# The attention sink as a column of the probabilities, and another order of the turns around the queries

## The chip, the cores and the metric

One Trainium2 chip, all 8 of its cores. Each core computes 256 of the 2048 tokens, with 130 tokens ahead of them that it computes again (128 for the attention window, 2 for the convolution); the cores don't talk to each other. The time is that of the slowest core in microseconds on the device, as the median of several runs of the whole program. A profile is one execution of it, and its rows count from the first instruction of the core.

## The reference, cut to what matters

One decoder layer: sliding-window attention with ALiBi and a learned sink for each head, a layer norm, and a gated convolution FFN with an embedding added. The change is in the attention alone. There are 16 query heads of 64 values on 2 key heads, and each query sees 128 keys back, itself among them:

```python
logits = scores - slopes * dist
logits = jnp.where(valid, logits, -jnp.inf)
m = jnp.maximum(jnp.max(logits, axis=-1, keepdims=True), sink)
pexp = jnp.exp(logits - m)
denom = jnp.sum(pexp, axis=-1, keepdims=True) + jnp.exp(sink - m)
probs = pexp / denom
out = probs @ v
```

So the sink counts in the maximum and in the sum, but no value belongs to it.

## The kernel before, in words

**Arithmetic.** Every product of the projections is taken in three matmuls of parts: each operand is split in a high part (a rounded copy, made by ScalarE) and a low part (what is left, a subtraction on VectorE or GpSimd). In the profile TensorE is PE, VectorE DVE, ScalarE ACT, GpSimd POOL. A weight of 128 x 1024 goes from HBM to a buffer `raw`, is copied by ACT to `w..h`, and DVE or POOL make `w..l` from both; six such pairs of buffers go round. PE may start on a weight when its low part is there (`low_done`).

**The work.** The list ORDER (L46) sets the order of the weights: keys, values and query 0 come with the tokens; then queries 1 to 7, the embedding, the output projection, the gate, and the FFN (up, up, down, 22 times), which takes most of the time. Heads are taken in pairs, one of each key head; pair j has query j. All engines have their orders written out by hand, and semaphores with constant counts between them; each engine works strictly in its own order, so an instruction that waits holds all behind it.

**Attention, for a pair j.** PE makes `project_q(j)` (24 matmuls, L362); DVE's `add_q` (L971) scales and adds the bias, ACT's `q_high` (L760) copies the high part, DVE's `low_q` (L976) subtracts. PE's `scores(j)` go to two banks of PSUM, 2 blocks of 128 queries by 2 heads, each against 256 keys. DVE's `logits(j)` (L980) adds the distances, writes the 256 values to `prob` and takes the minimum against the sink, `negm`. ACT's `exps(j)` (L764) takes the exponential of each row in place and sums it into `den`. PE's `turn_prob(j)` (L441) transposes them in 8 pieces of 128 x 128 (it waits for the logits of the pair and for the exps of each block), and `prob_out(j)` of ACT (L789) and of DVE (L1006) copy one block each out of PSUM. PE's `weigh_v(j)` (L446) multiplies with the values. For two pairs together DVE's `sum_sink` (L992) adds sink and minimum, ACT's `exp_sink` (L778) takes its exponential, DVE's `inverse` (L999) adds it to `den` and inverts, POOL's `spread_rden` (L1319) repeats the result along 64 columns, PE's `turn_rden` (L462) transposes that, ACT's `rden_out` (L772) copies it, and DVE's `divide_o` (L1013) multiplies. `o_high` and `low_o` split the result for the output projection.

**The passes.** PE's loop at L663, ACT's at L831 and DVE's at L1062 take two pairs at a time: j = 0, 2 and 4 (PAIRS is 8). While the softmax of pairs j and j + 1 runs on DVE and ACT, PE projects queries j + 2 and j + 3. The pairs 6 and 7 follow behind the loops, with the embedding's product in place of queries. In the pass j = 4 the order differs: query 7 is projected as a whole ahead of the turns.

**The halo.** The two tokens ahead of a core's own (for the convolution) need attention as well: 16 rows of all heads together. In the pass j = 4 ACT's `halo_queries(0)`, `(1)` (L823) gather their queries from `qh` and `ql` once query 7 is split; PE's `halo_scores` (L476) follow; DVE's `halo_logits` (L1047) and `halo_sink` (L1055), ACT's `halo_exps` (L782), and PE's `halo_turn_prob` (L486) between `scores(6)` and `scores(7)`.

Of the kernel before, what the change touches and what calls it, by code (L numbers as in the profile page):

```python
# [35 lines left out]
HR = HALO * PAIRS  # L36
ALPHA = 2.0 ** 0.25
# [58 lines left out]
def build(nc, first_in, pT_in, w_q, w_o, w_ple, w_gate, w_up, w_down, columns, tables, halo_tables, sinks,  # L96
# [4 lines left out]
    with ExitStack() as ctx:  # L101
# [16 lines left out]
        def share(*tensors):  # L118
# [19 lines left out]
        rdenT, prob1, probT1 = front[:, 0:4, TOK:FIRST_W], front[:, 4:8, 0:2 * P], front[:, 0:4, 0:KV * P]  # L138
# [9 lines left out]
        prob0, probT0, y = share([("prob0", [P, TB * KV, 2 * P], F32), ("probT0", [P, 2 * TB, KV * P], F32)],  # L148
# [18 lines left out]
        negm, esum, esink, den = (new(n, [P, 2, TB, KV]) for n in ("negm", "esum", "esink", "den"))  # L167
        rden, rden_b = new("rden", [P, 2, TB, KV]), new("rden_b", [P, 2, TB, KV, HD])
        hprob, hprobT, hprobT_first = new("hprob", [P, KV, HK]), new("hprobT", [P, KV, HR]), new("hprobT_first", [P, KV, HR])
        hqs = [new(f"hq{part}", [P, P], F32R) for part in ("h", "l")]  # L170
        ho = new("ho", [P, KV * HD])
        hsink, hm, hbias, hsmx, hesink, hden, hrden = (
            new(n, [P, KV]) for n in ("hsink", "hm", "hbias", "hsmx", "hesink", "hden", "hrden"))
# [28 lines left out]
        esum_ok = sem("esum_ok")  # L202
        esink_ok, prob_turned, probT_ok = sem("esink_ok"), sem("prob_turned"), [sem("probT_ok0"), sem("probT_ok1")]
# [109 lines left out]
        def _(pe):  # L313
# [349 lines left out]
            for j in range(0, PAIRS - 2, 2):  # L663
                scores(j)
                if j == 0:
                    pe.wait_ge(q_lo, 1)
                    pe.wait_ge(w_hi, UNIT["q", 2] + 1 - EARLY)
                    q_terms(2, 0, Q2_AHEAD, 0)
                    turn_v()
                scores(j + 1)  # L670
                if j == 0:
                    pe.wait_ge(q2_lo, 1)
                    q_terms(2, 0, Q2_AHEAD, 1)
                project_q(j + 2, 0 if j else Q2_AHEAD, KT)
                project_q(j + 3, 0, KT // 2)
                if j == PAIRS - 4:
                    project_q(j + 3, KT // 2, KT)
                turn_prob(j)
                turn_prob(j + 1)
                if j == PAIRS - 4:  # L680
                    halo_scores()
                else:
                    project_q(j + 3, KT // 2, KT)
                turn_rden(j // 2)
                for i in (j, j + 1):
                    weigh_v(i)
# [51 lines left out]
        def _(sc):  # L738
# [24 lines left out]

            def exps(j, first=0, end=TB):  # L764
                for b in range(first, end):
                    for h in range(KV):
                        sc.wait_ge(logits_ok, (j * TB + b) * KV + h + 1)
                        last = sc.activation(prob[j % 2][:, b * KV + h, :], prob[j % 2][:, b * KV + h, :], ACT.Exp, scale=-1.0,
                                             bias=negm[:, j % 2, b, h:h + 1], accum_out=den[:, j % 2, b, h:h + 1])
                    last.then_inc(exps_ok, 1)  # L770
# [7 lines left out]
            def exp_sink(group):  # L778
                sc.wait_ge(esum_ok, group + 1)
                sc.activation(esink[:, :, :, :], esum[:, :, :, :], ACT.Exp).then_inc(esink_ok, 1)  # L780

            def halo_exps():  # L782
                sc.wait_ge(h_max, 1)
                for h in range(KV):
                    sc.activation(hprob[0:HR, h, :], hprob[0:HR, h, :], ACT.Exp, scale=hal[0:HR, H_SLOPE + h:H_SLOPE + h + 1],
                                  bias=hbias[0:HR, h:h + 1], accum_out=hden[0:HR, h:h + 1])
                sc.activation(hesink[0:HR, :], hsmx[0:HR, :], ACT.Exp).then_inc(h_exp, 1)
# [21 lines left out]
            sc.activation(hesink[0:HR, :], ones[0:HR, 0:KV], ACT.Exp)  # L809
# [21 lines left out]
            for j in range(0, PAIRS - 2, 2):  # L831
                exps(j)
                exps(j + 1)
                exp_sink(j // 2)
                q_high(j + 2)
                if j == PAIRS - 4:
                    high("o", 0)
                    q_high(j + 3)
                    halo_queries(0)
                    halo_queries(1)  # L840
                prob_out(j)
                prob_out(j + 1)
                if j + 4 < PAIRS:
# [7 lines left out]
                if j == PAIRS - 6:  # L851
                    high("p", 0)
                if j == PAIRS - 4:
                    halo_exps()
                for i in (j, j + 1):
                    o_high(i)
            exps(PAIRS - 2)
            exps(PAIRS - 1)
            exp_sink(PAIRS // 2 - 1)
# [86 lines left out]
        def _(ve):  # L946
# [33 lines left out]
            def logits(j, first=0, end=TB):  # L980
# [4 lines left out]
                for b in range(first, end):  # L985
                    for h in range(KV):
                        ve.tensor_tensor_reduce(prob[j % 2][:, b * KV + h, :], bank[B_S[j % 2][h]][:, b * 2 * P:(b + 1) * 2 * P],
# [4 lines left out]
            def sum_sink(group):  # L992

                own()
                sinks_of = sink_b[:, :, 2 * group:2 * group + 2].rearrange("p h s -> p s h")
                ve.tensor_tensor(esum[:, :, :, :], negm[:, :, :, :], sinks_of.unsqueeze(2).to_broadcast([P, 2, TB, KV]),
                                 ALU.add).then_inc(esum_ok, 1)

            def inverse(group):  # L999
                ve.wait_ge(exps_ok, 2 * TB * (group + 1))  # L1000
                ve.wait_ge(esink_ok, group + 1)
                ve.tensor_tensor(den[:, :, :, :], den[:, :, :, :], esink[:, :, :, :], ALU.add)
                own()
# [36 lines left out]
            ve.tensor_scalar(nsink_b[:, :, :], sink_b[:, :, :], -1.0, None, ALU.mult)  # L1040
            ve.tensor_tensor(hsink[0:HR, :], hal[0:HR, H_SINK:H_SINK + KV], hal[0:HR, H_INV:H_INV + KV], ALU.mult)
# [5 lines left out]
            def halo_logits():  # L1047
                ve.wait_ge(h_qk, 1)
                for h in range(KV):
                    last = ve.tensor_tensor_reduce(hprob[0:HR, h, :], bank[B_HS[h]][0:HR, 0:HK],  # L1050
                                                   hal[0:HR, H_DIST:H_DIST + HK], 1.0, hsink[0:HR, h:h + 1],
# [3 lines left out]
            def halo_sink():  # L1055
                own()
                ve.scalar_tensor_tensor(hbias[0:HR, :], hm[0:HR, :], -1.0, hal[0:HR, H_SLOPE:H_SLOPE + KV],
                                        ALU.mult, ALU.mult)
                own()
                ve.tensor_tensor(hsmx[0:HR, :], hal[0:HR, H_SINK:H_SINK + KV], hbias[0:HR, :], ALU.add).then_inc(h_max, 1)  # L1060

            for j in range(0, PAIRS - 2, 2):  # L1062
# [29 lines left out]
            sum_sink(PAIRS // 2 - 1)  # L1092
# [368 lines left out]
```

## Time and profile before

| | |
|---|---|
| time, median of 3 runs | 320.32 us (320.06 to 320.68) |
| the profiled execution, first to last instruction | 318.5 us on the slowest of 8 cores (317.7 to 318.5) |
| its own time | not among the times; by the median some 1.8 us lie around the span |
| busy: PE, DVE, ACT, POOL | 307.4, 204.3, 182.9, 180.9 us |
| granted clock of PE, mean of a core | 0.993 to 0.998 |
| chain that ended last | PE 88%, DMA 4%, SP's queue 3%, DVE 1%, POOL 1%, ACT 1% |
| first pass, scores(2), scores(4), scores(6) start | from about 21.4, 34.8, 46.4, 58.9 us |
| output projection starts | 69.4 us |
| FFN | from about 106 to 311 us |

Rows of a timeline have the start, the duration, the engine, the line, the operation, what it writes and reads by the program's names, and how many instructions were merged; a bracket at the end tells how long the engine stood idle before it and what released it. `front` is the second buffer of the probabilities, `prob` the first, so a pair with an odd number shows as `front`. The ends of matmuls are modelled, so starts are what is compared.

### The profile page before, as it was taken

What the parts mean: (1) busy time and instruction counts of PE and PEld (TensorE: products, weight loads), DVE (VectorE), ACT (ScalarE), POOL (GpSimd) and SP (SyncE); (2) the same over time, 40 slices, a digit from 0 to 9 for tenths busy, and PEclk for the clock granted to TensorE, in tenths of its full rate; (3) what the DMA queues carried; (4) which work ended last, traced back from release to release, by engine and by line L of the source; (5) the groups of instructions that cost most, each with busy time, mean ns of one, the idle gap of its engine ahead of it and who ended that gap; (6) DMA issues with size and microseconds to landing.
All of it is one profiled execution on the core that took longest, in us unless ns stands there. A gap on an engine that the chain in (4) does not pass through costs nothing.

```text
span 318.5 us, 5870 instructions; the slowest of 8 cores (317.7 to 318.5 us)
## 1 busy us (share of the span) xinstructions
PE 307.4 (97%) x2225; PEld 283.1 (89%) x2225; DVE 204.3 (64%) x392; ACT 182.9 (57%) x329; POOL 180.9 (57%) x98
## 2 busy tenths in 40 slices
PE   7999999999998999999999999999999999999991
PEld 7898999779996888999999999999999999999980
DVE  2677767869966556355477766666666666663465
ACT  4649887886316539885555555555555555555400
POOL 1024757009820567999997556666555556598510
PEclk9999999999999999999999999999999999999997
DMA  7999716206493486455646766666665665654003
GB/s 186 285 334 311 239 52 198 68 3 192 120 286 130 125 272 185 158 186 200 198 146 192 203 191 200 198 200 198 196 177 165 198 194 170 176 179 137 0 4 130
DMA packets 16332, 55.57 MB, mean 174 GB/s; under 512 B 1952, under 2 KB 2096, under 8 KB 16304
## 3 DMA queue, kind: packets, MB, share of 16 engines
q1 hardware_dynamic: 16304, 55.19, 57.0%
q8 instruction: 18, 0.29, 0.4%
q14 instruction: 10, 0.08, 0.1%
HBM read 54.13 MB, written 1.05 MB: 173 GB/s over the span
## 4 chain that ended last, share of the span: by engine, by line
PE 88%; DMA 4%; SPq 3%; DVE 1%; POOL 1%; ACT 1%; issue 1%; DVEq 1%
PE bank L315 26%; PE bank L317 26%; PE bank L316 26%; DMA raw<-w_q 4%; PE bank L458 2%; PE bank L437 2%; PE bank L417 2%; SPq L284 1%; PE bank L524 1%; POOL w5l L1308 1%; PE bank L553 1%; PE bank L591 1%; PE bank L471 1%; PE bank L570 1%; SPq L288 0%
## 5 line engine op out<-in xcount | busy, mean ns | idle before, releaser
L921 ACT ACTIVATE tap<-bank,cols 128x256 f32<-128x256 f32 x44 | 24.9, 565 | 61.4 <-PE bank L317 61.4
L1241 DVE SCALAR_TENSOR_TENSOR tap<-bank,cols,tap 128x256 f32<-128x256 f32 x44 | 21.3, 483 | 54.2 <-ACT tap L921 54.2
L1308 POOL TENSOR_TENSOR w2l<-raw,w2h 128x1024 fp32r<-128x1024 f32 x14 | 35.7, 2550 | 24.7 <-ACT w2h L740 24.7
L1308 POOL TENSOR_TENSOR w5l<-raw,w5h 128x1024 fp32r<-128x1024 f32 x14 | 34.2, 2441 | 22.7 <-ACT w5h L740 22.7
L1308 POOL TENSOR_TENSOR w0l<-raw,w0h 128x1024 fp32r<-128x1024 f32 x13 | 32.4, 2490 | 13.0 <-ACT w0h L740 13.0
L1308 POOL TENSOR_TENSOR w3l<-raw,w3h 128x1024 fp32r<-128x1024 f32 x13 | 33.2, 2555 | 5.8 <-ACT w3h L740 5.8
L317 PE MATMUL bank<-x1h,w5l 128*128 128x258 f32 x88 | 24.9, 283 | 0.0
L316 PE MATMUL bank<-x1l,w5h 128*128 128x258 f32 x88 | 24.9, 283 | 0.0
L315 PE MATMUL bank<-x1h,w5h 128*128 128x258 f32 x88 | 24.8, 282 | 0.0
L1243 DVE SCALAR_TENSOR_TENSOR bank<-bank,cols,tap 128x256 f32<-128x256 f32 x44 | 21.7, 493 | 3.7 <-issue 0.4
L955 DVE TENSOR_TENSOR w4l<-raw,w4h 128x1024 fp32r<-128x1024 f32 x10 | 23.3, 2330 | 0.0
L955 DVE TENSOR_TENSOR w1l<-raw,w1h 128x1024 fp32r<-128x1024 f32 x10 | 23.1, 2311 | 0.0
L317 PE MATMUL bank<-x1h,w0l 128*128 128x258 f32 x80 | 22.7, 284 | 0.0
L315 PE MATMUL bank<-x1h,w3h 128*128 128x258 f32 x80 | 22.7, 283 | 0.0
L317 PE MATMUL bank<-x1h,w2l 128*128 128x258 f32 x80 | 22.6, 283 | 0.0
L315 PE MATMUL bank<-x1h,w0h 128*128 128x258 f32 x80 | 22.6, 282 | 0.0
L315 PE MATMUL bank<-x1h,w2h 128*128 128x258 f32 x80 | 22.6, 282 | 0.0
L316 PE MATMUL bank<-x1l,w0h 128*128 128x258 f32 x80 | 22.6, 282 | 0.0
L316 PE MATMUL bank<-x1l,w3h 128*128 128x258 f32 x80 | 22.6, 282 | 0.0
L316 PE MATMUL bank<-x1l,w2h 128*128 128x258 f32 x80 | 22.5, 282 | 0.0
L317 PE MATMUL bank<-x1h,w3l 128*128 128x258 f32 x80 | 22.4, 280 | 0.0
L740 ACT ACTIVATE w4h<-raw 128x1024 fp32r<-128x1024 f32 x15 | 15.9, 1059 | 5.6 <-DMA raw<-w_gate 3.6
(363 smaller groups left out, 1055.7 us busy)
## 6 DMA issues: line engine op xcount, KB each, us to landing
raw<-w_up SPq DMA_DIRECT2D x44, 512.0 KB, 6.4
raw<-w_down SPq DMA_DIRECT2D x22, 512.0 KB, 4.6
raw<-w_o SPq DMA_DIRECT2D x8, 512.0 KB, 4.5
raw<-w_gate SPq DMA_DIRECT2D x8, 512.0 KB, 6.5
front<-first_in SPq DMA_DIRECT2D x8, 385.0 KB, 8.4
raw<-w_q SPq DMA_DIRECT2D x6, 512.0 KB, 13.4
raw<-w_ple SPq DMA_DIRECT2D x2, 512.0 KB, 5.7
g_b<-ln_g SPq DMA_DIRECT2D x2, 512.0 KB, 7.1
```

Of the source, the lines that this page charges most:

```text
L315: pe.matmul(o, a[0], b[0], start=start, stop=False, skip_group_check=True)
L316: pe.matmul(o, a[0], b[1], start=False, stop=False, skip_group_check=True)
L317: return pe.matmul(o, a[1], b[0], start=False, stop=stop, skip_group_check=True)
L417: last = pe.matmul(bank[B_S[j % 2][h]][:, b * 2 * P:(b + 1) * 2 * P], qs[a][h * HD:(h + 1) * HD, j, HALO + b * P:HALO + (b + 1) * P], ks[e ...
L437: last = pe.transpose(bank[B_S[j % 2][b]][:, (2 * kt + h) * P:(2 * kt + h + 1) * P], prob[j % 2][:, b * KV + h, kt * P:(kt + 1) * P], iden ...
L458: last = pe.matmul(bank[B_PV[j % 2]][h * HD:(h + 1) * HD, first:end], v[:, t, h * HD:(h + 1) * HD], probT[j % 2][:, slots, h * P:(h + 1) * ...
L740: return sc.activation(o, i, ACT.Copy)
L921: sc.activation(tap[a][:, :], up_bank(kind, f)[:, HALO:NQ], ACT.Identity, scale=cols[:, c + 2:c + 3], bias=cols[:, c + 3:c + 4]).then_inc( ...
L955: ve.tensor_tensor(w[1][:, :], raw[u % RAW][:, :], f32(w[0][:, :]), ALU.subtract).then_inc(w_lo_ve, 1)
L1241: ve.scalar_tensor_tensor(tap[a][:, :], src[:, 1:1 + TOK], cols[:, c + 1:c + 2], tap[a][:, :], ALU.mult, ALU.add)
L1243: return ve.scalar_tensor_tensor(src[:, 0:TOK], src[:, 0:TOK], cols[:, c:c + 1], tap[a][:, :], ALU.mult, ALU.add)
L1308: gp.tensor_tensor(w[1][:, :], raw[u % RAW][:, :], f32(w[0][:, :]), ALU.subtract).then_inc(w_lo_gp, 1)
```

## The change

A row of probabilities is 260 columns wide now (PW), and column 256 (SINK) holds the sink with its sign turned. ACT writes it ahead of the exps of each two pairs (`set_sink`, from `nsink_b`, whose making now signals `sinks_neg`), followed by a drain of ACT's own; the exps run over 257 columns, so that their sum is the whole denominator. `sum_sink`, `exp_sink`, the add in `inverse` and the buffers `esum` and `esink` go. For the halo it is the same: `hprob` has a column for the sink, which DVE writes early in place of `hsink`, and `halo_sink` becomes `halo_bias`, two instructions of one column.

On PE `turn_prob(j)` now follows query j + 2, and `turn_prob(j + 1)` the first half of query j + 3 (in the pass j = 4 the whole of query 7); `halo_scores` stand between `weigh_v(4)` and `weigh_v(5)`. On ACT, in the pass j = 4, `prob_out(4)` comes ahead of and `prob_out(5)` behind the high part of the first output weight, both ahead of `q_high(7)` and the halo's queries; `halo_exps` stand between `o_high(4)` and `o_high(5)`. On DVE all passes have the order `prob_out(j)`, `prob_out(j + 1)`, `add_q(j + 3)`, `low_q(j + 3)`, `divide_o(j)`, in the pass j = 4 then `halo_logits` and `halo_bias`, then `divide_o(j + 1)`.

The diff without the declarations:

```diff
...
@@ -34,6 +34,8 @@
 NK = WINDOW + NQ
 HK = HALO + P
 HR = HALO * PAIRS
+SINK = 2 * P
+PW = 2 * P + 4
 ALPHA = 2.0 ** 0.25
 EPS = 1e-5
 MASKED = -1e30
...
@@ -672,18 +672,18 @@
                     pe.wait_ge(q2_lo, 1)
                     q_terms(2, 0, Q2_AHEAD, 1)
                 project_q(j + 2, 0 if j else Q2_AHEAD, KT)
+                turn_prob(j)
                 project_q(j + 3, 0, KT // 2)
+                if j < PAIRS - 4:
+                    turn_prob(j + 1)
+                project_q(j + 3, KT // 2, KT)
                 if j == PAIRS - 4:
-                    project_q(j + 3, KT // 2, KT)
-                turn_prob(j)
-                turn_prob(j + 1)
+                    turn_prob(j + 1)
+                turn_rden(j // 2)
+                weigh_v(j)
                 if j == PAIRS - 4:
                     halo_scores()
-                else:
-                    project_q(j + 3, KT // 2, KT)
-                turn_rden(j // 2)
-                for i in (j, j + 1):
-                    weigh_v(i)
+                weigh_v(j + 1)
 
             scores(PAIRS - 2)
             halo_turn_prob()
@@ -761,11 +761,21 @@
                 sc.wait_ge(q_sum, j + 1)
                 copy(qh[:, j, :], q_bank(j)[:, 0:NQ]).then_inc(q_hi, 1)
 
+            def set_sink(j):
+
+                if j == 0:
+                    sc.wait_ge(sinks_neg, 1)
+                if j >= 2:
+                    sc.wait_ge(prob_turned, TB * (j - 1))
+                copy(prob[j % 2][:, :, SINK:SINK + 1].rearrange("p (b h) s -> p b (h s)", b=TB),
+                     nsink_b[:, :, j].unsqueeze(1).to_broadcast([P, TB, KV]))
+
             def exps(j, first=0, end=TB):
                 for b in range(first, end):
                     for h in range(KV):
                         sc.wait_ge(logits_ok, (j * TB + b) * KV + h + 1)
-                        last = sc.activation(prob[j % 2][:, b * KV + h, :], prob[j % 2][:, b * KV + h, :], ACT.Exp, scale=-1.0,
+                        keys = prob[j % 2][:, b * KV + h, 0:SINK + 1]
+                        last = sc.activation(keys, keys, ACT.Exp, scale=-1.0,
                                              bias=negm[:, j % 2, b, h:h + 1], accum_out=den[:, j % 2, b, h:h + 1])
                     last.then_inc(exps_ok, 1)
 
@@ -775,16 +785,13 @@
                     sc.wait_ge(o_ok, 2 * group)
                 copy(rdenT, rden_bank(group)[:, :].rearrange("p (s q) -> p s q", q=P)).then_inc(rdenT_ok, 1)
 
-            def exp_sink(group):
-                sc.wait_ge(esum_ok, group + 1)
-                sc.activation(esink[:, :, :, :], esum[:, :, :, :], ACT.Exp).then_inc(esink_ok, 1)
-
             def halo_exps():
                 sc.wait_ge(h_max, 1)
                 for h in range(KV):
-                    sc.activation(hprob[0:HR, h, :], hprob[0:HR, h, :], ACT.Exp, scale=hal[0:HR, H_SLOPE + h:H_SLOPE + h + 1],
-                                  bias=hbias[0:HR, h:h + 1], accum_out=hden[0:HR, h:h + 1])
-                sc.activation(hesink[0:HR, :], hsmx[0:HR, :], ACT.Exp).then_inc(h_exp, 1)
+                    keys = hprob[0:HR, h, 0:HK + 1]
+                    last = sc.activation(keys, keys, ACT.Exp, scale=hal[0:HR, H_SLOPE + h:H_SLOPE + h + 1],
+                                         bias=hbias[0:HR, h:h + 1], accum_out=hden[0:HR, h:h + 1])
+                last.then_inc(h_exp, 1)
 
             def prob_out(j):
 
...
@@ -829,18 +836,21 @@
                 copy(hqs[i][:, 0:HR].rearrange("d (t j) -> d j t", t=HALO), qs[i][:, :, 0:HALO]).then_inc(hq_ok, 1)
 
             for j in range(0, PAIRS - 2, 2):
+                set_sink(j)
+                set_sink(j + 1)
+                sc.drain()
                 exps(j)
                 exps(j + 1)
-                exp_sink(j // 2)
                 q_high(j + 2)
+                prob_out(j)
                 if j == PAIRS - 4:
                     high("o", 0)
+                prob_out(j + 1)
+                if j == PAIRS - 4:
                     q_high(j + 3)
                     halo_queries(0)
                     halo_queries(1)
-                prob_out(j)
-                prob_out(j + 1)
-                if j + 4 < PAIRS:
+                else:
                     high("q", j + 4)
                     high("q", j + 5)
                     q_high(j + 3)
@@ -850,13 +860,15 @@
                 rden_out(j // 2)
                 if j == PAIRS - 6:
                     high("p", 0)
+                o_high(j)
                 if j == PAIRS - 4:
                     halo_exps()
-                for i in (j, j + 1):
-                    o_high(i)
+                o_high(j + 1)
+            set_sink(PAIRS - 2)
+            set_sink(PAIRS - 1)
+            sc.drain()
             exps(PAIRS - 2)
             exps(PAIRS - 1)
-            exp_sink(PAIRS // 2 - 1)
             prob_out(PAIRS - 2)
             prob_out(PAIRS - 1)
             ple_out(0, 1)
@@ -984,23 +996,13 @@
                     ve.wait_ge(prob_turned, TB * (j - 1))
                 for b in range(first, end):
                     for h in range(KV):
-                        ve.tensor_tensor_reduce(prob[j % 2][:, b * KV + h, :], bank[B_S[j % 2][h]][:, b * 2 * P:(b + 1) * 2 * P],
+                        ve.tensor_tensor_reduce(prob[j % 2][:, b * KV + h, 0:2 * P], bank[B_S[j % 2][h]][:, b * 2 * P:(b + 1) * 2 * P],
                                                 table[:, T_DIST + b * 2 * P:T_DIST + (b + 1) * 2 * P],
                                                 -SLOPES[h * PAIRS + j], nsink_b[:, h, j:j + 1],
                                                 ALU.add, ALU.min, negm[:, j % 2, b, h:h + 1]).then_inc(logits_ok, 1)
 
-            def sum_sink(group):
-
-                own()
-                sinks_of = sink_b[:, :, 2 * group:2 * group + 2].rearrange("p h s -> p s h")
-                ve.tensor_tensor(esum[:, :, :, :], negm[:, :, :, :], sinks_of.unsqueeze(2).to_broadcast([P, 2, TB, KV]),
-                                 ALU.add).then_inc(esum_ok, 1)
-
             def inverse(group):
                 ve.wait_ge(exps_ok, 2 * TB * (group + 1))
-                ve.wait_ge(esink_ok, group + 1)
-                ve.tensor_tensor(den[:, :, :, :], den[:, :, :, :], esink[:, :, :, :], ALU.add)
-                own()
                 ve.reciprocal(rden[:, :, :, :], den[:, :, :, :]).then_inc(rden_ok, 1)
 
             def prob_out(j):
...
@@ -1047,41 +1049,35 @@
             def halo_logits():
                 ve.wait_ge(h_qk, 1)
                 for h in range(KV):
-                    last = ve.tensor_tensor_reduce(hprob[0:HR, h, :], bank[B_HS[h]][0:HR, 0:HK],
-                                                   hal[0:HR, H_DIST:H_DIST + HK], 1.0, hsink[0:HR, h:h + 1],
+                    last = ve.tensor_tensor_reduce(hprob[0:HR, h, 0:HK], bank[B_HS[h]][0:HR, 0:HK],
+                                                   hal[0:HR, H_DIST:H_DIST + HK], 1.0, hprob[0:HR, h, HK:HK + 1],
                                                    ALU.add, ALU.max, hm[0:HR, h:h + 1])
                 last.then_inc(h_read, 1)
 
-            def halo_sink():
+            def halo_bias():
                 own()
-                ve.scalar_tensor_tensor(hbias[0:HR, :], hm[0:HR, :], -1.0, hal[0:HR, H_SLOPE:H_SLOPE + KV],
-                                        ALU.mult, ALU.mult)
-                own()
-                ve.tensor_tensor(hsmx[0:HR, :], hal[0:HR, H_SINK:H_SINK + KV], hbias[0:HR, :], ALU.add).then_inc(h_max, 1)
+                for h in range(KV):
+                    last = ve.tensor_scalar(hbias[0:HR, h:h + 1], hm[0:HR, h:h + 1], -1.0, hal[0:HR, H_SLOPE + h:H_SLOPE + h + 1],
+                                            ALU.mult, ALU.mult)
+                last.then_inc(h_max, 1)
 
             for j in range(0, PAIRS - 2, 2):
                 logits(j)
                 if j >= 2:
                     low_o(j - 1)
                 logits(j + 1)
-                sum_sink(j // 2)
                 add_q(j + 2)
                 low_q(j + 2)
                 inverse(j // 2)
+                prob_out(j)
+                prob_out(j + 1)
+                add_q(j + 3)
+                low_q(j + 3)
+                divide_o(j)
                 if j == PAIRS - 4:
-                    add_q(j + 3)
-                    low_q(j + 3)
-                    prob_out(j)
                     halo_logits()
-                    prob_out(j + 1)
-                    halo_sink()
-                else:
-                    prob_out(j)
-                    prob_out(j + 1)
-                    add_q(j + 3)
-                    low_q(j + 3)
-                for i in (j, j + 1):
-                    divide_o(i)
+                    halo_bias()
+                divide_o(j + 1)
                 if j < PAIRS - 4:
                     low_o(j)
             logits(PAIRS - 2, 0, 1)
@@ -1089,17 +1085,15 @@
             logits(PAIRS - 2, 1, TB)
             low_o(PAIRS - 3)
             logits(PAIRS - 1)
-            sum_sink(PAIRS // 2 - 1)
             ve.wait_ge(h_turned, 1)
             ve.tensor_copy(hprobT[:, :, :].rearrange("p h r -> p (h r)"), bank[B_H][:, 0:KV * HR])
             ve.tensor_copy(hprobT_first[0:HALO, :, :].rearrange("p h r -> p (h r)"),
                            bank[B_H][0:HALO, KV * HR:2 * KV * HR]).then_inc(h_probT, 1)
             prob_out(PAIRS - 2)
             ve.wait_ge(h_exp, 1)
-            ve.tensor_tensor(hden[0:HR, :], hden[0:HR, :], hesink[0:HR, :], ALU.add)
-            own()
             ve.reciprocal(hrden[0:HR, :], hden[0:HR, :])
             inverse(PAIRS // 2 - 1)
+            own()
             ve.wait_ge(h_pv, 1)
             ve.tensor_tensor(ho[0:HR, :].rearrange("r (h d) -> r h d", h=KV),
                              bank[B_H][0:HR, TOK:TOK + KV * HD].rearrange("r (h d) -> r h d", h=KV),
...
```

## Rows read from the trace of the kernel before

**Rows 1.** Busy us and instructions by stretch, granted clock, share and rate of DMA:
```profile
20.00:311.00 291.00, 289.06 (x2120) 266.12 (x2119) 190.50 (x367) 172.11 (x308) 178.77 (x85) 1.00 0.56 170
```
**Rows 2.** Timeline of PE, first pass: last of query 2, query 3, turns:
```profile
26.75 0.28 PE L317 MATMUL bank<-xh,w4l 128*128 128x258 f32 x1
27.63 0.36 PE L315 MATMUL bank<-xh,w5h 128*128 128x258 f32 x1 [0.59 <-POOL w5l L1308]
...
29.15 1.04 PE L437 MATMUL bank<-ident,prob 128*128 128x128 f32 x8
...
31.01 0.28 PE L316 MATMUL bank<-xl,w5h 128*128 128x258 f32 x1
```
**Rows 3.** Timeline of ACT, first pass: ends of exps, exp of the sinks:
```profile
27.32 0.18 ACT L768 ACTIVATION_READ_ACCUMULATOR prob<-prob,negm 128x1 f32 x1
...
29.39 0.19 ACT L780 ACTIVATE esink<-esum 128x8 f32<-128x8 f32 x1
29.48 0.36 ACT L740 ACTIVATE qh<-bank 128x258 fp32r<-128x258 f32 x1
```
**Rows 4.** Timeline of DVE: instructions on both sides of a drain:
```profile
63.83 0.08 DVE L987 DVE_READ_ACCUMULATOR2_ANT negm<- 128x1 f32 x1
64.01 0.17 DVE L996 TENSOR_TENSOR esum<-negm,sink_b 128x8 f32<-128x8 f32 x1
```
**Rows 5.** Timeline, second pass: end of exps(2), end of query 4:
```profile
38.21 0.19 ACT L768 ACTIVATION_READ_ACCUMULATOR prob<-prob,negm 128x1 f32 x1
...
39.35 0.28 PE L315 MATMUL bank<-xh,w1h 128*128 128x258 f32 x1
```
**Rows 6.** Timeline of PE, third pass and the beginning of the last:
```profile
54.81 1.04 PE L437 MATMUL bank<-ident,front 128*128 128x128 f32 x8
55.89 0.33 PE L480 MATMUL bank<-kh,hqh 64*128 64x130 f32 x2
...
56.45 0.63 PE L471 MATMUL bank<-ident,rden_b 128*128 128x128 f32 x4
57.01 1.09 PE L458 MATMUL bank<-probT,v 128*64 128x256 f32 x12
...
58.90 0.38 PE L417 MATMUL bank<-kh,qh 64*128 64x256 f32 x2
...
59.81 0.29 PE L489 MATMUL bank<-ident,hprob 16*128 16x16 f32 x2
...
60.09 0.39 PE L417 MATMUL bank<-kh,qh 64*128 64x256 f32 x2
...
63.21 1.03 PE L437 MATMUL bank<-ident,prob 128*128 128x128 f32 x8
```
**Rows 7.** Timeline: turns and copy of pair 3; add_q(7), second halo copy:
```profile
41.67 1.04 PE L437 MATMUL bank<-ident,front 128*128 128x128 f32 x8
...
42.74 0.69 DVE L1011 COPY front<-bank 128x512 f32<-128x512 f32 x1 [0.18 <-PE bank L437]
...
54.14 0.55 DVE L973 TENSOR_SCALAR bank<-bank,table,bqs 128x258 f32<-128x258 f32 x1 [0.93 <-PE bank L317]
...
55.60 0.23 ACT L740 ACTIVATE hql<-ql 128x16 fp32r<-128x16 f32 x1 [0.17 <-DVE ql L978]
```
**Rows 8.** Timeline of ACT and DVE: rden_out, divide_o; the halo's softmax:
```profile
45.06 0.59 ACT L740 ACTIVATE front<-bank 128x512 f32<-128x512 f32 x1
...
45.73 0.43 DVE L1018 TENSOR_TENSOR bank<-bank,front 128x256 f32<-128x256 f32 x1
...
56.48 0.34 DVE L1050 CUSTOM_DVE_ANT_0 hprob<-bank,hal,hsink 16x130 f32<-16x130 f32 x1 [0.31 <-PE bank L480]
...
58.03 0.15 DVE L1060 TENSOR_TENSOR hsmx<-hal,hbias 16x2 f32<-16x2 f32 x1
58.22 0.49 ACT L785 ACTIVATE hprob<-hprob,hbias,hal 16x130 f32<-16x130 f32 x1 [0.50 <-DVE hsmx L1060]
...
59.09 0.19 ACT L785 ACTIVATION_READ_ACCUMULATOR hprob<-hprob,hbias,hal 16x1 f32 x1
```

More of the change, by code:

```diff
@@ L137, in build @@
         x_raw = front[:, :, FIRST_W:FIRST_W + NK]
-        rdenT, prob1, probT1 = front[:, 0:4, TOK:FIRST_W], front[:, 4:8, 0:2 * P], front[:, 0:4, 0:KV * P]
+        rdenT, prob1, probT1 = front[:, 0:4, TOK:FIRST_W], front[:, 4:8, 0:PW], front[:, 0:4, 0:KV * P]
         xh, xl, x1h, x1l = share([("xh", [P, KT, NK], F32R), ("xl", [P, KT, NK], F32R)],
@@ L147, in build @@
                                  [("zn", [P, TB, D], F32), ("gate", [P, TB, D], F32)])
-        prob0, probT0, y = share([("prob0", [P, TB * KV, 2 * P], F32), ("probT0", [P, 2 * TB, KV * P], F32)],
+        prob0, probT0, y = share([("prob0", [P, TB * KV, PW], F32), ("probT0", [P, 2 * TB, KV * P], F32)],
                                  [("y", [P, TB, D], F32)])
@@ L166, in build @@
         bqs = new("bqs", [P, PAIRS])
-        negm, esum, esink, den = (new(n, [P, 2, TB, KV]) for n in ("negm", "esum", "esink", "den"))
+        negm, den = (new(n, [P, 2, TB, KV]) for n in ("negm", "den"))
         rden, rden_b = new("rden", [P, 2, TB, KV]), new("rden_b", [P, 2, TB, KV, HD])
-        hprob, hprobT, hprobT_first = new("hprob", [P, KV, HK]), new("hprobT", [P, KV, HR]), new("hprobT_first", [P, KV, HR])
+        hprob, hprobT, hprobT_first = new("hprob", [P, KV, HK + 2]), new("hprobT", [P, KV, HR]), new("hprobT_first", [P, KV, HR])
         hqs = [new(f"hq{part}", [P, P], F32R) for part in ("h", "l")]
         ho = new("ho", [P, KV * HD])
-        hsink, hm, hbias, hsmx, hesink, hden, hrden = (
-            new(n, [P, KV]) for n in ("hsink", "hm", "hbias", "hsmx", "hesink", "hden", "hrden"))
+        hm, hbias, warm, hden, hrden = (new(n, [P, KV]) for n in ("hm", "hbias", "warm", "hden", "hrden"))
         hmean, hvar = new("hmean", [P, HALO]), new("hvar", [P, HALO])
@@ L201, in build @@
         qk_ps, logits_ok, exps_ok, rden_ok = sem("qk_ps"), sem("logits_ok"), sem("exps_ok"), sem("rden_ok")
-        esum_ok = sem("esum_ok")
-        esink_ok, prob_turned, probT_ok = sem("esink_ok"), sem("prob_turned"), [sem("probT_ok0"), sem("probT_ok1")]
+        sinks_neg, prob_turned, probT_ok = sem("sinks_neg"), sem("prob_turned"), [sem("probT_ok0"), sem("probT_ok1")]
         rden_spread, h_read = sem("rden_spread"), sem("h_read")
@@ L808, in _ @@
             sc.wait_ge(ones_ok, 1)
-            sc.activation(hesink[0:HR, :], ones[0:HR, 0:KV], ACT.Exp)
+            sc.activation(warm[0:HR, :], ones[0:HR, 0:KV], ACT.Exp)
             for k in range(KT):
@@ L1039, in _ @@
             ve.wait_ge(hal_in, 16)
-            ve.tensor_scalar(nsink_b[:, :, :], sink_b[:, :, :], -1.0, None, ALU.mult)
-            ve.tensor_tensor(hsink[0:HR, :], hal[0:HR, H_SINK:H_SINK + KV], hal[0:HR, H_INV:H_INV + KV], ALU.mult)
+            ve.tensor_scalar(nsink_b[:, :, :], sink_b[:, :, :], -1.0, None, ALU.mult).then_inc(sinks_neg, 1)
+            ve.tensor_tensor(hprob[0:HR, :, HK], hal[0:HR, H_SINK:H_SINK + KV], hal[0:HR, H_INV:H_INV + KV], ALU.mult)
             own()
```

## The prediction

> **What bounds the kernel now.** I read the cores' spans first (all eight within 0.8 us, clocks alike), then the busy time by stretch, the engines' timelines over the attention part, and who waits before each PE instruction. From 20 to 311 us PE is busy 289.06 of 291.00 us at a granted clock of 1.00 [rows 1]. So the end is set by PE's own queue: an instruction taken off another engine is worth nothing unless PE stood waiting for it, and a hole that opens in PE's queue reaches the end in full, as PE has no idle time later in which to regain it. The changed part has two holes. One is in the first pass: PE issues its last matmul on query 2 at 26.75 and its next at 27.63, held by POOL's low half of w5 [rows 2]; at the usual 0.12 us a matmul it could have gone on at 26.87. The other is in the third: the turns of pairs 4 and 5 end at 55.68 (eight from 54.81, at 0.109 each) and the halo scores start at 55.89, held by ScalarE's copy of the halo query [rows 6].
>
> The sum is made against the profiled execution: 318.5 us from its first to its last instruction. What lies around that is 320.32 - 318.5 = 1.8 us by the median of the timed runs, and the change touches none of it.
>
> **Work removed from DVE and ScalarE.** Per pass go the sum for the sinks, the add to the denominators, two drains and one exp of 8 values [rows 3, 4]. I price them at nothing: PE waits for none of them. What they give is a little slack to the inverse and the spread. The exps run over 257 columns, not 256: one part in 256 of instructions that take some half a microsecond, nothing.
>
> **Work added to ScalarE.** Two copies of 4 values and a drain stand ahead of the exps of each pass. No copy of 4 is in the trace; the exp of 8 takes 0.19 and the next instruction starts 0.09 after it [rows 3], so the two copies end after 0.28. No ScalarE drain is there either. Behind a DVE drain the next instruction starts 0.10 after the end of the last [rows 4]. I take X = 0.28 + 0.09 = 0.37 us. From below X is 0, should the copies be hidden as a whole; from above the drain is worth as much as a whole exp, 0.49 [rows 8], and X is 0.77. In the later passes ScalarE idles about half a microsecond ahead of the exps, which covers X.
>
> **First pass: turns of pair 0 go into the hole.** Before, the second block of exps(0) is done at 27.32 + 0.18 = 27.50 [rows 3]. After, it is done X later, and PE, which needs some 0.06 to see it, turns that block at 27.93. From there: four turns, 0.44; half of query 3, 12 x 0.12 = 1.44; eight turns of pair 1, 0.87 (their exps are done by 29.39, when the exp of the sinks starts [rows 3], so now by 29.76, and the second block is reached at 30.25); the other half, 1.44. Query 3 ends at 32.12, with a little for the waits 32.17. Before, its second half issues from 30.89 (31.01 less 0.12) [rows 2] and ends at 32.34. Gain 0.17; with the bounds of X from a gain of 0.57 to a loss of 0.23.
>
> **Splitting the turns.** From the first of the 16 turns at 29.15 to the second matmul behind them at 31.01 is 1.86 us [rows 2], and 16 x 0.109 + 0.12 is 1.86: going from turns to matmuls costs nothing, and two changes instead of one cost nothing. In the second pass turn_prob(2) comes 12 matmuls earlier, at 39.35, when exps(2) have been done since 38.21 + 0.19 = 38.40 [rows 5]; turn_prob(4) has the same slack. Zero, up to 0.1 if a start is held.
>
> **Third pass: the halo's queries fall behind the turns of pair 5.** Turns and query 7 are the same sum of matmuls in another order, so turn_prob(5) still starts at 54.81. The edit moves halo_scores on PE behind turn_rden and weigh_v(4). But on DVE add_q(7), low_q(7) now stand behind prob_out(5), in order, and prob_out(5) waits for all turns of pair 5. Before, add_q(7) started at 54.14, as soon as query 7 was there. After:
> - prob_out(5) starts as long after its turns as in the second pass: 42.74 - 41.67 = 1.07 [rows 7], so at 55.88. It takes 0.69, the next starts 0.60 to 0.69 later; I take 0.60: add_q(7) at 56.48.
> - from add_q(7) over q_high(7) and low_q(7) to the second halo copy is 55.60 - 54.14 = 1.46, to halo_scores 55.89 - 54.14 = 1.75 [rows 6, 7]: halo copy at 57.94, halo_scores at 58.23.
> - PE is there earlier: turns end 55.68, turn_rden 0.56, weigh_v(4) 0.95 (half of 58.90 - 57.01) [rows 6]: 57.19. It stands 1.04 us.
> - halo_scores 0.57, weigh_v(5) 0.95: scores(6) start at 59.75, before at 58.90. That is 0.85 late; the hole of 0.2 that goes is in it.
>
> **Then halo_turn_prob comes too early.** It follows scores(6) (0.91 [rows 6]) and so is reached at 60.66. What it needs, halo_exps, has moved as well. ScalarE's rden_out(2) waits behind the halo copies: 57.94 + 0.13 = 58.07. divide_o(4) starts 45.73 - 45.06 = 0.67 later [rows 8], 58.74, and holds DVE's halo_logits, though their scores are there 0.59 after PE began, at 58.82, until 59.09. Two of these, 0.62; the drain, 0.10; the two biases, the second 0.08 behind: 59.89. From the last bias to the exps 58.22 - 58.03 = 0.19, the exps themselves 59.09 + 0.19 - 58.22 = 1.06 [rows 8], done at 61.14, seen at 61.20. PE stands another 0.54. halo_turn_prob 0.28: scores(7) start at 61.48, before at 60.09. Loss on this pass 1.39.
>
> **Last pass.** ScalarE's o_high(5), the sinks and the drain follow halo_exps, so exps(6) start near 61.7 and end two microseconds later, 63.7. turn_prob(6) is reached at 63.21 + 1.39 = 64.60 [rows 6]. Covered by 0.9 us; all behind it is late by the same 1.39, and nothing is added.
>
> Sum: -0.17 + 0 + 1.39 = +1.2 us: 319.7 us of span, 321.5 us of time.
>
> **The rivals.**
> *The halo's queries come in time (faster).* Place: DVE's queue in the third pass. If PE's cover behind turn_prob(5), 1.51 us of turn_rden and weigh_v(4), were longer than the way from the last turn to the halo copy, the old hole of 0.2 would go and the first pass would give its 0.17 to 0.57: 319.6 to 320.0. It decides at whether prob_out(5) and add_q(7) together delay the query by under 1.5 us. For it: halo_scores does move back by that much. Against: 58.23 - 55.68 = 2.55 us, and DVE works in order. 0.06.
> *Only the first stall (no change that can be measured).* If the halo's softmax is ready when PE is, as when divide_o(4) does not hold it and the bias is shorter, the loss is 0.85, and with the best first pass, 0.57, there remains 0.3: 320.6. For it: the second stall rests on seven small steps. Against: six of them have a row. 0.12.
> *ScalarE's drain holds the exps.* Should it cost as much as two exps, 2 x 0.49 = 0.98, X is 1.26; turn_prob(0) then gets its second block at 28.82, and the first pass loses 0.72 instead of gaining 0.17; exps(6) end at 64.6, just in time. Together 0.72 + 1.39 = 2.1: 322.4. For it: no row prices a drain on this engine. Against: DVE's is 0.10, and ScalarE has nothing but two tiny copies to empty. 0.12.
> On that last rival the Trainium skill bears: ScalarE: Activation LUTs, What ACT_TABLE_LOAD costs, puts the drain that goes with a table load at some 1.38 us. If this drain were like that one, X would be 1.66, and my estimate by that page is a loss of 1.1 in the first pass, 1.4 in the third and 0.4 at turn_prob(6): some 323.2 us. No run here shows a drain on this engine yet.
>
> **Numbers.** The forecast has 0.70, its own range 320.9 to 322.2: the first pass from -0.57 to +0.23, the stalls of the third by some 0.3 either way. The range that is to hold the time 8 times in 10 reaches a little into the second and third rival: 320.7 to 322.5. Under 0.2%, 0.64 us, this kernel can't be told from no change. Faster 0.06, within 0.12, slower 0.82.
>
> **What would show it.** Right: PE idle of about 1 us ahead of the halo scores, released by ScalarE's halo copy, and about 0.5 ahead of the halo's turns, released by the exps of the halo; prob_out(5) on DVE ahead of add_q(7), which starts 1.7 us or so behind the start of turn_prob(5); in the first pass the turns of pair 0 before 28.4 and PE's hole cut in two. 
## The result, and the profile after

The changed kernel takes 321.73 us (median of 11 runs, the kernel before 320.46 beside it), 1.0041 of the time before (95% interval 1.0032 to 1.0051): 1.3 us slower, forecast 321.5. (Medians are of all runs; the ratios and their intervals, here and below, leave out the executions in which one die ran at a lower clock.) The profiled execution took 321.85 us, its slowest core 320.1 us from first to last instruction; over the eight cores the median span went from 318.0 to 319.2.

From the page of the kernel after:

```profile
span 320.1 us, 5855 instructions; the slowest of 8 cores (318.7 to 320.1 us)
## 1 busy us (share of the span) xinstructions
PE 307.5 (96%) x2225; PEld 283.1 (88%) x2225; DVE 202.3 (63%) x383; ACT 182.7 (57%) x332; POOL 180.9 (57%) x98
```

PE's work is what it was, 307.5 us; DVE has lost nine instructions and 2 us. So the time came into PE's waits. These are the ones of the kernel after that the kernel before did not have (engine, tile, line, what it waited for, us in total, times, longest):

```profile
PE bank L480 <- ACT hql L740: 0.9, 1, 0.9
PE bank L489 <- ACT hprob L792: 0.5, 1, 0.5
PE bank L437 <- ACT prob L778: 0.4, 1, 0.4
PE bank L384 <- ACT w4h L740: 0.3, 1, 0.3
```

The 0.6 us that the kernel before waited for POOL's low half of w5 is gone from the list. The last of the four goes back to a transfer: ScalarE's copy of w4 stood 1.02 us for it on this core. The third is in the first pass, further below. The first two stand in the third pass, in PE's timeline (rows as in [rows 6]):

```profile
55.06 1.04 PE L437 MATMUL bank<-ident,front 128*128 128x128 f32 x8
55.93 0.60 PE L471 MATMUL bank<-ident,rden_b 128*128 128x128 f32 x4
56.46 1.09 PE L458 MATMUL bank<-probT,v 128*64 128x256 f32 x12
58.48 0.33 PE L480 MATMUL bank<-kh,hqh 64*128 64x130 f32 x2 [0.93 <-ACT hql L740]
...
59.98 0.38 PE L417 MATMUL bank<-kh,qh 64*128 64x256 f32 x2
...
61.46 0.29 PE L489 MATMUL bank<-ident,hprob 16*128 16x16 f32 x2 [0.49 <-ACT hprob L792]
...
61.74 0.39 PE L417 MATMUL bank<-kh,qh 64*128 64x256 f32 x2
```

halo_scores wait 0.93 us for ScalarE's second halo copy, halo_turn_prob 0.49 us for the exps of the halo. Why they are late stands in the timelines of DVE and ACT over the same stretch (rows as in [rows 7, 8]):

```profile
56.13 0.69 DVE L1013 COPY front<-bank 128x512 f32<-128x512 f32 x1 [2.42 <-PE bank L437]
56.74 0.55 DVE L985 TENSOR_SCALAR bank<-bank,table,bqs 128x258 f32<-128x258 f32 x1
...
58.94 0.43 DVE L1020 TENSOR_TENSOR bank<-bank,front 128x256 f32<-128x256 f32 x1 [0.77 <-ACT front L740]
59.28 0.33 DVE L1052 CUSTOM_DVE_ANT_0 hprob<-bank,hal,hprob 16x130 f32<-16x130 f32 x1
```

```profile
58.20 0.23 ACT L740 ACTIVATE hql<-ql 128x16 fp32r<-128x16 f32 x1 [0.17 <-DVE ql L990]
58.32 0.58 ACT L740 ACTIVATE front<-bank 128x512 f32<-128x512 f32 x1
...
60.34 0.49 ACT L792 ACTIVATE hprob<-hprob,hbias,hal 16x131 f32<-16x131 f32 x1 [0.56 <-DVE hbias L1060]
...
61.22 0.19 ACT L792 ACTIVATION_READ_ACCUMULATOR hprob<-hprob,hbias,hal 16x1 f32 x1
```

DVE stood idle for 2.42 us until the turns of pair 5 were there, copied them (prob_out(5)), and then began add_q(7), whose query had been complete for over a microsecond: 1.68 behind the start of the turns, where before it started ahead of them. From add_q(7) to the halo copy it is 58.20 - 56.74 = 1.46, as in [rows 7].

To compare kernels apart from the cores' different starts I take intervals between PE's own marks, on all eight cores:

| interval on PE, us (median of 8 cores) | before | after | widest spread over the cores |
|---|---|---|---|
| scores(2) to scores(4), second pass | 11.66 | 11.67 | 0.02 |
| turns of pair 5 to halo_scores | 1.08 | 3.42 | 0.01 |
| halo_scores to scores(6) | 3.01 | 1.50 | 0.01 |
| scores(6) to scores(7) | 1.19 | 1.76 | 0.01 |
| scores(2) to scores(7) | 25.35 | 26.70 | 0.03 |
| scores(2) to the gates' first matmul, behind the layer norm | 64.97 | 66.28 | 0.09 |

The third pass gives 1.35 us, the same on each core, and nothing of it is given back by the layer norm. From scores(1) to scores(2), the first pass, the cores differ: 10.23 to 11.13 before, 10.22 to 11.04 after. There ScalarE's and PE's starts show this (two timelines, ACT and then PE):

```profile
24.31 1.06 ACT L740 ACTIVATE w5h<-raw 128x1024 fp32r<-128x1024 f32 x1 [1.49 <-DMA raw<-w_q]
...
25.81 0.19 ACT L740 ACTIVATE prob<-nsink_b 128x4 f32<-128x4 f32 x1
25.90 0.19 ACT L740 ACTIVATE front<-nsink_b 128x4 f32<-128x4 f32 x1
26.16 0.52 ACT L778 ACTIVATE prob<-prob,negm 128x257 f32<-128x257 f32 x1
...
28.06 0.19 ACT L778 ACTIVATION_READ_ACCUMULATOR prob<-prob,negm 128x1 f32 x1
```

```profile
27.08 0.28 PE L317 MATMUL bank<-xh,w4l 128*128 128x258 f32 x1
27.41 0.63 PE L437 MATMUL bank<-ident,prob 128*128 128x128 f32 x4
28.39 0.63 PE L437 MATMUL bank<-ident,prob 128*128 128x128 f32 x4 [0.35 <-ACT prob L778]
28.77 0.36 PE L315 MATMUL bank<-xh,w5h 128*128 128x258 f32 x1
...
30.30 1.03 PE L437 MATMUL bank<-ident,front 128*128 128x128 f32 x8
```

The turns of pair 0 stand in the old hole and cut it in two, as intended; the second block waits 0.35 us for its exps. ScalarE starts to copy w5 0.30 us after scores(1) here, and 0.25 after it on the core that the page of the kernel before shows, so w5 is about equally late on both.

### The profile page after: what moved, and what is told of

The parts are those of the page before. It is cut to its first block, busy times and chain, and to the rows that moved or that the text cites. A ratio compares the mean times of both kernels' runs of the same rounds, so it can differ in the third digit from the quotient of the medians.

```text
span 320.1 us, 5855 instructions; the slowest of 8 cores (318.7 to 320.1 us)
## 1 busy us (share of the span) xinstructions
PE 307.5 (96%) x2225; PEld 283.1 (88%) x2225; DVE 202.3 (63%) x383; ACT 182.7 (57%) x332; POOL 180.9 (57%) x98
## 4 chain that ended last, share of the span: by engine, by line
PE 86%; DMA 4%; SPq 3%; ACT 2%; DVE 2%; issue 1%; DVEq 1%; POOL 0%; ACTq 0%
PE bank L315 26%; PE bank L317 25%; PE bank L316 25%; DMA raw<-w_q 4%; PE bank L437 2%; PE bank L458 2%; PE bank L417 1%; SPq L284 1%; PE bank L524 1%; PE bank L553 1%; PE bank L591 1%; ACT prob L778 1%; PE bank L570 1%; PE bank L471 0%; DVEq L961 0%
```

## The experiments

Three theories were set against each other. DVE: the halo's queries hang behind DVE's prob_out(5). ACT: they hang behind ScalarE's prob_out(5). SINK: the copies and the drain for the sink's column make the loss. Later runs test what is left of the loss and the price of the sink's copies.

**a1_dve_order.** One edit to the changed kernel, on DVE:

```diff
                 prob_out(j)
+                if j == PAIRS - 4:
+                    add_q(j + 3)
+                    low_q(j + 3)
                 prob_out(j + 1)
-                add_q(j + 3)
-                low_q(j + 3)
+                if j < PAIRS - 4:
+                    add_q(j + 3)
+                    low_q(j + 3)
```

> The changed kernel with DVE's order of the third pass alone put back: add_q(7) and low_q(7) ahead of prob_out(5). Theory DVE (the halo's queries hang behind DVE's copy of pair 5's turns): the stall of 0.93 us ahead of halo_scores goes; from scores(2) to scores(7) 26.71 us become 25.6, as about 0.4 of a stall ahead of halo_turn_prob stays; time 320.6 us, 1.1 less than the changed kernel. Theory ACT (ScalarE's prob_out(5), ahead of q_high(7) and the halo copies, holds them): halo_scores still wait some 0.5 us or more, time 321.3 or above. Theory SINK (the copies and the drain on ScalarE make the loss): nothing moves, 321.7.

Measured: 320.86 us, 1.0002 of before (0.9992 to 1.0011). scores(2) to scores(7) 25.58. DVE and PE in its timeline:

```profile
55.92 0.55 DVE L985 TENSOR_SCALAR bank<-bank,table,bqs 128x258 f32<-128x258 f32 x1 [1.55 <-PE bank L317]
57.26 0.43 DVE L990 TENSOR_TENSOR ql<-bank,qh 128x258 fp32r<-128x258 f32 x1 [0.79 <-ACT qh L740]
57.61 0.68 DVE L1013 COPY front<-bank 128x512 f32<-128x512 f32 x1
```

```profile
55.72 1.04 PE L437 MATMUL bank<-ident,front 128*128 128x128 f32 x8
...
58.14 0.33 PE L480 MATMUL bank<-kh,hqh 64*128 64x130 f32 x2
...
61.00 0.29 PE L489 MATMUL bank<-ident,hprob 16*128 16x16 f32 x2 [0.37 <-ACT hprob L792]
```

add_q(7) now starts 0.20 behind the start of the turns, not 1.68, and halo_scores wait no more; 0.37 us of wait are left ahead of halo_turn_prob. Two instructions in another place on an engine that is two thirds busy are worth 1.12 us. ScalarE's prob_out(5) still stands ahead of q_high(7) here, so theory ACT falls.

**a2_act_order.** The mirror image, on ScalarE alone:

```diff
+                if j == PAIRS - 4:
+                    q_high(j + 3)
+                    halo_queries(0)
+                    halo_queries(1)
                 prob_out(j + 1)
-                if j == PAIRS - 4:
-                    q_high(j + 3)
-                    halo_queries(0)
-                    halo_queries(1)
-                else:
+                if j < PAIRS - 4:
```

> The changed kernel with ScalarE's order of the third pass alone put back: q_high(7) and both halo copies ahead of prob_out(5). Theory DVE: q_high(7) still waits for add_q(7), which stands behind DVE's prob_out(5), so nothing moves: stall ahead of halo_scores 0.9, scores(2) to scores(7) 26.7 us, time 321.7 us. Theory ACT: the stall goes, time 320.7. Theory SINK: 321.7.

Measured: 1.0049 of before (1.0035 to 1.0062). The stall ahead of halo_scores is untouched, as theory DVE has it, but "nothing moves" missed: scores(2) to scores(7) takes 27.19, half a microsecond more than the changed kernel.

```profile
58.29 1.07 ACT L740 ACTIVATE front<-bank 128x512 f32<-128x512 f32 x2
```

```profile
58.45 0.33 PE L480 MATMUL bank<-kh,hqh 64*128 64x130 f32 x2 [0.93 <-ACT hql L740]
...
61.93 0.29 PE L489 MATMUL bank<-ident,hprob 16*128 16x16 f32 x2 [0.79 <-ACT hprob L792]
```

ScalarE has two copies behind the halo's queries now, prob_out(5) and rden_out(2). weigh_v(5) gets its probabilities later (halo_scores to scores(6) 1.70, not 1.50), and rden_out(2), on which divide_o(4) and by it the halo's softmax wait, is a copy later: 0.79 us of stall in place of 0.49.

**b1_column_alone** and **b2_order_alone.** The two halves of the change, each by itself: b1 has set_sink, the drain, PW and the 257 columns, with the order of the kernel before on all engines; b2 has the order of the changed kernel with sum_sink, exp_sink and the add.

> The sink's column with its copies, drain and exps over 257 columns, in the order of the kernel before on all engines. Theories DVE and ACT: the same as before, 320.5 us within 0.3, scores(2) to scores(7) 25.3 us. Theory SINK: the loss is here, 321.5 us or so.

> The order of the changed kernel on all engines, with the sinks summed as before (sum_sink, exp_sink, the add). Theories DVE and ACT: the whole loss is here, scores(2) to scores(7) 26.7 us, 321.6 us; up to 0.3 less than the changed kernel, if the copies and the drain on ScalarE cost in the first pass what the trace makes likely, 0.35 less the 0.09 of the exp of the sinks. Theory SINK: as before, 320.5 or less.

Measured: b1 0.9994 (0.9985 to 1.0003), scores(2) to scores(7) 25.34; b2 1.0035 (1.0022 to 1.0048), 26.84. From PE's waits, first in b1, then in b2:

```profile
PE bank L315 <- POOL w5l L1306: 0.6, 1, 0.6
```

```profile
PE bank L480 <- ACT hql L740: 0.9, 1, 0.9
...
PE bank L489 <- ACT hesink L787: 0.6, 1, 0.6
```

b1 has the old hole of the first pass and none of the new waits; b2 has both stalls. The whole loss is in the order; theory SINK falls. In b2 the wait from scores(6) to the halo's turns is longer by 0.15 us than in the changed kernel (1.63, not 1.48): its halo path still has the extra exp for the sinks and a second drain, which fits, though no run parts the two.

**The first pass, from the traces of all these runs.** Let x be how long after scores(1) ScalarE starts to copy w5; a transfer sets it, and it differs from core to core. Where w5 is late, the time from scores(1) to scores(2) is x and a constant:

| kernel | late cores | from scores(1) to scores(2), less x |
|---|---|---|
| before, b1 (turns together) | 9 with x over -0.25 | 10.79 to 10.82 |
| after, a1, a2, a3 (turns split, sinks ahead of the exps) | 15 with x over -0.25 | 10.70 to 10.73 |
| b2, a5 (turns split, no copies or drain ahead of the exps) | 5 with x over 0 | 10.33 to 10.36 |

Where w5 is in time (x under -0.7), each of them takes 10.20 to 10.24. So the split turns are worth 0.45 us on a late core and nothing where w5 is in time, and the sink's two copies and drain take 0.36 of that back: the exps start 1.85 us behind the start of w5's copy with them and 1.49 without. Between the two groups lie two cores of the kernel before (x -0.63 and -0.62) that take 10.48 and 10.50: there POOL had only just ended the low half of w4 when it began that of w5 (24.58 on core 1), and PE stood some 0.2 us. Cores of the split kernels that are as late (a3, b2) take 10.21 to 10.23.

**a3_dve_order_late_turn.** a1, and

```diff
             scores(PAIRS - 2)
-            halo_turn_prob()
             scores(PAIRS - 1)
+            halo_turn_prob()
```

> a1 (DVE takes query 7 ahead of prob_out(5)) and PE takes halo_turn_prob behind scores(7) instead of ahead of it. Theory (what is left of the loss, 0.23 us from scores(2) to scores(7), is the wait for the halo's exps): the 0.4 us stall is covered by scores(7); from scores(2) to the output of the first layer norm on PE 64.7 us, before 64.98, the changed kernel 66.27; time 0.2 to 0.3 below the kernel before. Rival (the stall moves on to where its result is used, or to turn_prob(6)): from scores(2) on as long as a1, 65.15; time as before.

Measured: 0.9993 (0.9972 to 1.0014); scores(2) to the gates 64.70, before 64.97, a1 65.15. The stall is gone and does not come back elsewhere; by the time alone this kernel can't be told from the one before.

**a4_early_sinks.** a3, and the sinks of the first pass on ScalarE where it waits for the transfer of w5:

```diff
             q_high(1)
+            set_sink(0)
+            set_sink(1)
+            sc.drain()
             high("q", 3)
...
             for j in range(0, PAIRS - 2, 2):
-                set_sink(j)
-                set_sink(j + 1)
-                sc.drain()
+                if j:
+                    set_sink(j)
+                    set_sink(j + 1)
+                    sc.drain()
```

> a3, and the sinks of the first pass are written on ScalarE with their drain ahead of its copy of w5, where it waits for a transfer, instead of ahead of the exps. Theory: in the first pass the exps start 1.49 us behind w5's copy, not 1.85, so where w5 is late (its copy starts over 0.3 us after scores(1)... by that start x) the pass from scores(1) to scores(2) takes x + 10.35, not x + 10.71; the floor stays 10.23. Time: with the late core setting the end, up to 0.36 below a3, 0.4 to 0.6 below the kernel before. Rival (the copies and the drain cost the first pass nothing): as a3.

Measured: 320.06 us, 0.9978 of before (0.9963 to 0.9994), the lowest median of all: by the ratios some 0.7 us under the kernel before and 2 under the changed one (the median of the kernel before beside it was 320.58). Its interval overlaps that of a3, so the times alone don't show what the early sinks add. ScalarE's timeline, and PE's halo turns:

```profile
23.91 0.39 ACT L740 ACTIVATE qh<-bank 128x258 fp32r<-128x258 f32 x1 [0.84 <-DVE bank L989]
24.19 0.20 ACT L740 ACTIVATE prob<-nsink_b 128x4 f32<-128x4 f32 x1
24.28 0.20 ACT L740 ACTIVATE front<-nsink_b 128x4 f32<-128x4 f32 x1
24.55 1.06 ACT L740 ACTIVATE w5h<-raw 128x1024 fp32r<-128x1024 f32 x1
...
26.04 0.50 ACT L778 ACTIVATE prob<-prob,negm 128x257 f32<-128x257 f32 x1
```

```profile
60.63 0.29 PE L489 MATMUL bank<-ident,hprob 16*128 16x16 f32 x2
```

The exps start 1.49 behind the start of w5's copy, and the halo turns wait for nothing. In this profile no core had w5 late (x below -0.1 on all), so all stood at the floor of 10.2; the new constant is shown by the late cores of a5, which has the same sinks.

**a5_halo_beside_scores.** a4, with halo_scores behind weigh_v(5), halo_exps between exps(6) and exps(7), halo_turn_prob behind turn_prob(6). On DVE divide_o(5) goes ahead of halo_logits, and prob_out(6) ahead of the halo's copies.

> a4, and halo_scores stand behind weigh_v(5), next to scores(6); halo_exps between exps(6) and exps(7), halo_turn_prob behind turn_prob(6). Theory: PE waits for the halo nowhere, and two changes between 64-column and 64-row matmuls go, some 0.1 to 0.2 each: from scores(2) to the first layer norm's output 64.4 to 64.5 us; time 0.6 to 0.8 below the kernel before. Rival (exps(7), now a microsecond later, hold turn_prob(7)): 0.3 or more of it is lost again, as a4 or slower.

Measured: 1.0007 (0.9990 to 1.0024), scores(2) to the gates 65.47, 0.75 more than a4: a miss. PE's timeline, then two rows of DVE:

```profile
57.84 1.09 PE L458 MATMUL bank<-front,v 128*64 128x256 f32 x12 [0.22 <-DVE front L1016]
...
62.83 0.50 PE L524 MATMUL bank<-w4h,ph 128*128 128x512 f32 x1 [0.33 <-DVE ol L1027]
...
64.60 0.29 PE L489 MATMUL bank<-ident,hprob 16*128 16x16 f32 x2
...
64.87 0.50 PE L524 MATMUL bank<-w4h,ph 128*128 128x512 f32 x1
```

```profile
59.03 0.43 DVE L1023 TENSOR_TENSOR bank<-bank,front 128x256 f32<-128x256 f32 x1 [0.74 <-PE bank L458]
...
62.37 0.41 DVE L1027 TENSOR_TENSOR ol<-bank,oh 128x256 fp32r<-128x256 f32 x1
```

The rival named for it, exps(7), was not the cause: PE starts turn_prob(7) without a wait. halo_scores had been the cover under which DVE's prob_out(5) was done: with them away weigh_v(5) waits 0.22. PE then waits 0.33 for the embedding's bank, which DVE frees later: divide_o(5), now ahead of the halo's logits, stands 0.74 for weigh_v(5), the logits of pair 6 follow behind both, and low_o(5) starts at 62.37, in a4 at 61.98, while the turns of pair 5 start within 0.05 of each other (55.12 and 55.07). And the halo's turns between turn_prob(6) and the embedding push PE's next 128-row matmul from 0.79 behind the start of the turns (a4) to 1.24, 0.45 us for four small matmuls that took 0.27 between scores and embedding. The gain from the changes of matmul shape is there (halo_scores to scores(6) 0.39), but smaller than this.

**c1_eight_more_drains.** Nine drains on ScalarE in place of one:

```diff
                 set_sink(j + 1)
                 sc.drain()
+                for _ in range(8):
+                    sc.drain()
                 exps(j)
...
             set_sink(PAIRS - 1)
             sc.drain()
+            for _ in range(8):
+                sc.drain()
             exps(PAIRS - 2)
```

> The changed kernel with nine drains on ScalarE in place of one ahead of the exps of each two pairs. If a drain of an emptied engine is only its own issue, some 0.05 us each, the exps of the first pass start 2.2 to 2.4 us behind w5's copy instead of 1.85, and the stalls of the third pass stay. If each drain holds the engine for about half a microsecond or for 1.4, the first exps come 4 or 11 us later and all passes stall in front of the turns.

```profile
24.47 1.05 ACT L740 ACTIVATE w5h<-raw 128x1024 fp32r<-128x1024 f32 x1
...
26.05 0.20 ACT L740 ACTIVATE front<-nsink_b 128x4 f32<-128x4 f32 x1
26.59 0.51 ACT L778 ACTIVATE prob<-prob,negm 128x257 f32<-128x257 f32 x1 [0.35 <-DVE negm L1015]
```

The exps start 2.12 us behind the start of w5's copy (2.11 to 2.13 on seven of the eight cores), where one drain gave 1.85: about 0.28 for eight, 0.035 each, a little under the 2.2 to 2.4 expected. The stalls of the third pass stay, at 0.93 and 0.50. The first drain lies between 26.09 and 26.16 in the timeline of the changed kernel above, 0.07 us; but as ScalarE's copies start 0.09 after each other, ahead of each other's end, and the exp 0.26 after the second, that drain sets the exps back by some 0.17. The one execution took 322.1 us.

## Why the prediction was right, and where it was not

**The halo's queries behind the turns.** The step that carried the sum held in each part. Predicted from the start of the turns to halo_scores: 1.07 + 0.60 + 1.75 = 3.42; measured 3.42. To scores(6): 1.52 predicted, 1.50 measured. a1 and a2 show that this order on DVE, and not ScalarE's, is the cause.

**The second stall.** Predicted 0.54, the loss by scores(7) 1.39; measured 0.49 and 1.35. That divide_o(4) holds the halo's logits, the step on which the rival "only the first stall" hung, is in the rows: 58.94, with halo_logits behind it at 59.28. a3 shows that the place of halo_turn_prob makes the stall into a loss. The rivals "in time" and "only the first stall" are refuted by the 1.04 and 0.54 of the text having come as 0.93 and 0.49 (the profile counts from the modelled end of the matmul before).

**The last pass, the splitting of the turns, the removed work.** No stall at turn_prob(6), no cost of the split (second pass 11.66 and 11.67), nothing gained from the shorter DVE: as forecast.

**ScalarE's drain.** X was taken as 0.37 and is 0.36; the rival with a long drain falls by c1. The Trainium skill (ScalarE: Activation LUTs, What ACT_TABLE_LOAD costs) has some 1.38 us for the drain that goes with a table load. The drain here, behind two copies of 4 values, took 0.07 and eight more 0.035 each, so here a drain that goes with no table load is far shorter.

**The first pass** is the term that was mis-sized. The text gave a gain of 0.17 us, from the one core of the page. Measured against the same lateness of w5 it is 0.08 on a late core (10.80 to 10.72) and nothing where w5 is in time, which was so for about half of the cores. What failed on a late core is the hand-over from the exps to the turns, for which the text took 0.06 us: on the late cores of the changed kernel it is 0.14 to 0.15 (28.25 to 28.39 in the timelines above), and the rest of the sum came within 0.02. Why it is longer than from the halo copy to halo_scores (58.43 to 58.48) stays open. The text missed as well that the hole that it wanted to fill is set by a transfer that comes at another time on each core and in each run. The page shows the slowest core, on which it came late: from the last matmul on w4 to the first on w5 it is 0.88 us there, on the other cores 0.11 to 0.96. The size was within the range given, whose largest gain, 0.57, is 0.54 by the text's own figures (0.17 + 0.37); the 0.45 that the split can give on a late core were mostly used up by X.

So on the late cores the sum is 1.35 - 0.08 = 1.27, against the 1.22 of the text. That is closer than its two terms, as the loss came out 0.04 smaller and the gain 0.09 smaller.

## What to carry to other kernels

When an instruction is moved on the engine that sets the end, look at what feeds it on the others: an engine that works in order makes a due instruction wait behind a copy whose input is not there yet, and DVE's idle time ahead of that copy (2.42 us here) is the sign. Work that PE does while a chain of small steps runs is that chain's cover; moving the work away or the chain under it later costs as if the chain were PE's own. And a hole read from the slowest core's profile should be looked up on the other cores before a gain is put on it.

## What the runs showed that was not expected

Between the same marks on PE, all eight cores agree within 0.03 us over 25 us, while the times of one kernel spread over about a microsecond; a difference of 0.14 us from scores(2) to scores(7) (b2 against the changed kernel) was plain in the trace and would have been lost in the time.

What four matmuls of 16 rows (halo_turn_prob) cost depends on their neighbours: 0.27 us between score matmuls of 64 rows and the 128-row embedding (a4), 0.36 between score matmuls on both sides (scores(6) to scores(7) takes 1.19 before and 0.83 in a3), and 0.45 between the 128-row turns and the embedding (a5). The Trainium skill (TensorEngine Tiling (Array Packing), Key Properties) states that a change of tiling mode drains the engine; these rows, and the 0.39 from halo_scores to scores(6) when both have 64 rows, agree with it, though no run parts such a drain from what else these matmuls cost.
